# Gate and up products of two thirds of the frames as seven block products

**Profile.** The page is one execution under the profiler, slowest core; times in us unless marked ns, Lnnn a source line. Parts: engine busy times, 40 slices in busy tenths (PEclk is TensorE's granted clock), DMA queues, the critical chain, the costliest instruction groups (busy, mean ns, idle before and its releaser), DMA issues.

```text
span 2911.5 us, 50158 instructions
## 1 busy us (share of the span) xinstructions
PE 2785.5 (96%) x18410; PEld 2596.1 (89%) x18410; DVE 1355.1 (47%) x2465; ACT 1284.0 (44%) x2345; POOL 63.8 (2%) x114
## 2 busy tenths in 40 slices
PE   6899999999999999999989999998999999999998
PEld 4656999899999999999978787887999999999997
DVE  4365555456544543544334343445465444435443
ACT  5455333346434433533345444545464333334333
POOL 0000000000000000000010000000000000000000
PEclk9999999999999999999999999999999999999998
DMA  8476111214445444544321111112134444444444
GB/s 325 144 281 236 37 31 41 91 44 118 136 136 151 139 135 140 151 138 137 121 70 47 47 46 47 47 47 87 46 109 135 134 138 137 135 136 135 137 134 137
DMA packets 521831, 340.72 MB, mean 117 GB/s; under 512 B 36204, under 2 KB 506964, under 8 KB 515124
## 3 DMA queue, kind: packets, MB, share of 16 engines
q1 hardware_dynamic: 514692, 304.77, 34.7%
q0 software_dynamic: 6960, 33.43, 3.3%
HBM read 319.90 MB, written 23.44 MB: 118 GB/s over the span
## 4 chain that ended last, share of the span: by engine, by line
PE 88%; ACT 6%; DVE 3%; issue 2%; ACTq 1%; DMA 0%; DVEq 0%; SPq 0%; POOL 0%
PE psum L815 11%; PE psum L817 11%; PE psum L816 11%; PE psum L805 8%; PE psum L807 7%; PE psum L806 7%; PE psum L1332 6%; PE psum L1334 6%; PE psum L1333 6%; PE psum L980 3%; PE psum L998 3%; PE psum L968 3%; ACT norm_buf L1505 1%; PE psum L911 1%; PE psum L949 1%
## 5 line engine op out<-in xcount | busy, mean ns | idle before, releaser
L2499 DVE TENSOR_TENSOR f_lo<-f_raw,f_hi 128x1024 fp32r<-128x1024 f32 (+1 forms) x400 | 477.3, 1193 | 518.6 <-ACT f_hi L1836 518.6
L815 PE MATMUL psum<-h_hi,f_hi 128*128 128x352 f32 x2048 | 663.1, 324 | 3.1 <-DVE f_lo L2499 3.1
L817 PE MATMUL psum<-h_hi,f_lo 128*128 128x352 f32 x2048 | 657.3, 321 | 0.0
L816 PE MATMUL psum<-h_lo,f_hi 128*128 128x352 f32 x2048 | 656.7, 321 | 0.0
L1836 ACT ACTIVATE f_hi<-f_raw 128x1024 fp32r<-128x1024 f32 (+1 forms) x400 | 410.8, 1027 | 237.9 <-DMA f_raw<-in_w_ffn_down 204.8
L805 PE MATMUL psum<-h_hi,w_hi 128*128 128x352 f32 x1104 | 379.4, 344 | 15.2 <-DVE h_lo L2081 7.1
L815 PEld LDWEIGHTS psum<-h_hi,f_hi 128*128 128x128 f32 x2048 | 384.2, 188 | 6.4 <-issue 6.4
L817 PEld LDWEIGHTS psum<-h_hi,f_lo 128*128 128x128 f32 x2048 | 385.0, 188 | 0.0
L816 PEld LDWEIGHTS psum<-h_lo,f_hi 128*128 128x128 f32 x2048 | 385.0, 188 | 0.0
L807 PE MATMUL psum<-h_hi,w_lo 128*128 128x352 f32 x1104 | 361.3, 327 | 0.0
L806 PE MATMUL psum<-h_lo,w_hi 128*128 128x352 f32 x1104 | 360.9, 327 | 0.0
(11 more groups left out here) (370 smaller groups left out, 3494.9 us busy)
## 6 DMA issues: line engine op xcount, KB each, us to landing
f_raw<-in_w_ffn_gate SPq DMA_DIRECT2D x256, 192.0 KB, 2.6
f_raw<-in_w_ffn_up SPq DMA_DIRECT2D x256, 192.0 KB, 2.7
ada_m<-in_w_ada SPq DMA_DIRECT2D x20, 2048.0 KB, 7.9
f_raw<-in_w_ffn_down SPq DMA_DIRECT2D x192, 192.0 KB, 2.5
f_raw<-in_w_ffn_down SPq DMA_DIRECT2D x240, 128.0 KB, 2.4
f_raw<-in_w_ffn_gate SPq DMA_DIRECT2D x128, 128.0 KB, 2.7
f_raw<-in_w_ffn_up SPq DMA_DIRECT2D x128, 128.0 KB, 2.8
w_raw<-in_w_in_c SPq DMA_DIRECT2D x48, 192.0 KB, 2.6
```

Of the source, the lines that this page charges most:

```text
L815: nc.tensor.matmul(psum[:, b, 0:TW], w[0][:, k], hi[:, k, c], start=k == first, stop=False)
L816: nc.tensor.matmul(psum[:, b, 0:TW], w[0][:, k], lo[:, k, c], start=False, stop=False)
L817: last = nc.tensor.matmul(psum[:, b, 0:TW], w[1][:, k], hi[:, k, c], start=False, stop=k == stop)
L2499: V.tensor_tensor(f_lo[s4][:, 0:kn], f_raw[s4][:, 0:kn], f_hi[s4][:, 0:kn].bitcast(F32), ALU.subtract).then_inc(fw_lo, 1)
```

**Old kernel.**

- time, median of 3 (lowest to highest): 2916.25 us (2915.62 to 2920.41)
- the profiled execution, its span: 2913.09 us, 2911.5 us
- mean granted TensorE clock, share of full: 0.979
- TensorE busy: 2785.5 us, 96% of the span
- VectorE busy: 1355.1 us, 47%
- ScalarE busy: 1284.0 us, 44%
- chain of waits: share of TensorE: 88%
- gate and up products (lines 815 to 817): 2048 seen at each of 3 lines
- down products (lines 1332 to 1334): 1056 at each of 3 lines

**Reference program.**

```python
def swiglu(h, i, W):
    return (jax.nn.silu(h @ W['w_ffn_gate'][i]) * (h @ W['w_ffn_up'][i])) @ W['w_ffn_down'][i]

def trunk(x, c, caches, W):
    for i in range(DEPTH):
        ...
        h = rmsnorm(x, g[2]) * (1 + sc2) + sh2
        x = x + gt2 * rmsnorm(swiglu(h, i, W), g[3])
```

**Modification.** The first third keeps its path. For the second and third thirds the gate and up products of a feature tile form a 2 x 2 block product: gate and up by the two halves of the model width (512 each), times the halves by the two thirds. Eight block products of 4 k tiles become seven (Winograd's form of Strassen's method): sums of weight blocks (S1, S2, S4) and of frame blocks are made by VectorE before they are split, and the seven results are added to gate and up by VectorE in `sums4` and `up_pair`. Each weight is now loaded and split once for the two thirds. The 22 feature tiles go in groups of 7, 7 and 8, each followed by its part of the down products, which VectorE adds up in SBUF. The weight buffers take the room of x, so x is written to memory before, and its thirds come back to other places later; the output is stored from these.

```diff
+HK = KD // 2
+GROUPS = ((0, 7), (7, 14), (14, NFF))
...
+        A11, A12, A21, A22, S1, S2, S4 = range(7)
+        P_BANK = {"P1": 0, "P6": 1, "P2": 2, "P7": 5, "P5": 4, "P4": 3, "P3": 6}
...
+                def load_w(f):
...
+                    for c, s, w, n in ((A11, wg_loaded, wg, 3), (A21, wu_loaded, wu, 6)):
+                        if first > 1:
+                            sp.wait_ge(ws_pe, PRODUCTS * (F - 2) + n)
+                        elif first == 0 and f:
+                            sp.wait_ge(ws_pe, PRODUCTS * (F - 1) + n)
+                        for a in range(2):
+                            sp.dma_start(w_raw4[i][:, c + a].rearrange("p (k n) -> p k n", k=HK), w[:, HK * a:HK * a + HK, 128 * f:128 * f + 128]
+                                         ).then_inc(s[i], 16)
...
+            def product(i, part, hi, lo, name):
+                out = psum[:, P_BANK[name], 0:TW]
+                for k in range(HK):
+                    nc.tensor.matmul(out, w_hi4[i][:, part, k], hi[:, k], start=k == 0, stop=False)
+                    nc.tensor.matmul(out, w_hi4[i][:, part, k], lo[:, k], start=False, stop=False)
+                    op = nc.tensor.matmul(out, w_lo4[i][:, part, k], hi[:, k], start=False, stop=k == HK - 1)
+                op.then_inc(ws_pe, 1)
...
+            def seven(layer, f):
+                F, i = NFF * layer + f, w_slot(f)
+                first = f == GROUPS[group_of(f)][0]
+                block_ = lambda k, tt: (h_hi[:, k:k + HK, tt_cols(tt)], h_lo[:, k:k + HK, tt_cols(tt)])
+                pe.wait_ge(ws_lo, 2 * F + 1)
+                if f == 0:
+                    pe.wait_ge(f_y, 8 * layer + 6)
+                elif first:
+                    pe.wait_ge(dn_y, 48 * layer + 16 * group_of(f) - 1)
+                else:
+                    pe.wait_ge(p1_ok, F)
+                product(i, A11, *block_(0, 1), "P1")
+                first_hook(layer, f, 0)
+                pe.wait_ge(ws_lo, 2 * F + 2)
+                if f == 0:
+                    pe.wait_ge(f_y, 8 * layer + 7)
+                    pe.wait_ge(tc_lo, 4 * layer + 3)
+                else:
+                    pe.wait_ge(u_ok, u_count(F - 1, UC))
+                product(i, S2, *block_(HK, 0), "P6")
+                first_hook(layer, f, 1)
+                if f == 0:
+                    pe.wait_ge(f_y, 8 * layer + 8)
+                product(i, A12, *block_(HK, 1), "P2")
+                if F:
+                    pe.wait_ge(u_ok, u_count(F - 1, UU))
+                product(i, A21, *block_(0, 2), "P7")
+                if F:
+                    pe.wait_ge(u_ok, u_count(F - 1, CC))
+                product(i, S1, *block_(0, 0), "P5")
+                first_hook(layer, f, 2)
+                if f == 0:
+                    pe.wait_ge(tc_lo, 4 * layer + 4)
+                elif first:
+                    pe.wait_ge(dn_y, 48 * layer + 16 * group_of(f))
+                product(i, A22, t4_hi, t4_lo, "P4")
+                if F:
+                    pe.wait_ge(u_ok, u_count(F - 1, LAST_C))
+                product(i, S4, *block_(HK, 2), "P3")
...
-                for tt in range(NTT):
-                    p = 3 * layer + tt
-                    def pair_up(m, tt=tt, p=p):
...
+                for g, (a, b) in enumerate(GROUPS):
+                    for f in range(a, b):
+                        seven(layer, f)
+                    down(layer, g)
...
+            def sum_w(layer, f, part):
+                i = w_slot(f)
+                w = w_raw4[i]
+                if part == 0:
+                    dve.wait_ge(wu_loaded[i], 32 * w_fills(layer, f))
+                    V.tensor_tensor(w[:, S1], w[:, A21], w[:, A22], ALU.add)
+                if part == 1:
+                    dve.wait_ge(wg_loaded[i], 32 * w_fills(layer, f))
+                    dve.drain()
+                    V.tensor_tensor(w[:, A21:S2 + 1:S2 - A21], w[:, A21:S1 + 1:S1 - A21], w[:, A11:A11 + 1].to_broadcast([128, 2, HK * 128]),
+                                    ALU.subtract).then_inc(ws_sum, 1)
+                if part == 2:
+                    dve.drain()
+                    V.tensor_tensor(w[:, S4], w[:, A12], w[:, S2], ALU.subtract).then_inc(ws_sum, 1)
+            def low_w(layer, f, part):
+                i, F = w_slot(f), NFF * layer + f
+                dve.wait_ge(ws_hi, 2 * F + part + 1)
+                c = (slice(0, 4), slice(4, 7))[part]
+                if part == 0:
+                    dve.drain()
+                flat = lambda a: a.rearrange("p b k n -> p b (k n)")
+                V.tensor_tensor(flat(w_lo4[i][:, c]), w_raw4[i][:, c], flat(w_hi4[i][:, c]).bitcast(F32), ALU.subtract).then_inc(ws_lo, 1)
...
+            def sum_t(step):
+                if step == 0:
+                    V.tensor_tensor(norm_buf[:, k0, c0], lo_of(k0, c2), lo_of(k0, c1), ALU.subtract)
+                    V.tensor_tensor(y_mix[:, k0, c0], hi_of(k0, c2), hi_of(k0, c1), ALU.subtract)
...
+                if step == 4:
+                    V.tensor_tensor(t4_tmp[:, :, :], hi_of(k1, c1), hi_of(k1, c0), ALU.subtract)
+                    V.tensor_tensor(t4_raw[:, :, :], lo_of(k1, c1), lo_of(k1, c0), ALU.subtract)
+                    dve.drain()
+                    V.tensor_tensor(t4_raw[:, :, :], t4_raw[:, :, :], t4_tmp[:, :, :], ALU.add).then_inc(tc_raw, 1)
...
+            def low_t(layer, i):
...
+            def low_f(layer, f):
+                F, k = NFF * layer + f, f - GROUPS[group_of(f)][0]
+                dve.wait_ge(fphi_ok, F + 1)
+                V.tensor_tensor(fp_lo[:, k], up_pair[:, :, :], fp_hi[:, k].bitcast(F32), ALU.subtract).then_inc(fplo_ok, 1)
...
+            def last_sum(layer, f):
+                F = NFF * layer + f
+                dve.wait_ge(ws_pe, PRODUCTS * (F + 1))
+                V.tensor_tensor(sums4[:, 2, :], sums4[:, 2, :], bank(P_BANK["P3"], TW), ALU.add).then_inc(u_ok, 1)
+            def gated(layer, f):
+                F = NFF * layer + f
+                dve.wait_ge(g_ok, F + 1)
+                V.tensor_tensor(up_pair[:, :, :], sums4[:, 1:3, :], up_pair[:, :, :], ALU.mult).then_inc(prod_ok, 1)
...
+            def seven(layer, f):
+                F, (a, b) = NFF * layer + f, GROUPS[group_of(f)]
+                more = f < b - 1
+                if f > a:
+                    last_sum(layer, f - 1)
+                if more:
+                    sum_w(layer, f + 1, 0)
+                if f > a:
+                    gated(layer, f - 1)
+                if more:
+                    sum_w(layer, f + 1, 1)
+                    sum_w(layer, f + 1, 2)
+                if f > a:
+                    low_f(layer, f - 1)
+                if f == 0:
+                    mean_square(3 + 4 * layer, 0, 7)
+                dve.wait_ge(ws_pe, PRODUCTS * F + 3)
+                dve.wait_ge(p1_ok, F + 1)
+                V.tensor_tensor(sums4[:, 0:2, :], sums4[:, 3:4, :].to_broadcast([128, 2, TW]), banks2(P_BANK["P6"]), ALU.add).then_inc(u_ok, 1)
+                if f == 0:
+                    diagonals(3 + 4 * layer, 0)
+                if f in (1, 2):
+                    rms_y(3 + 4 * layer, 0, f - 1, 7)
+                if f in (3, 4):
+                    add_y(3 + 4 * layer, 0, f - 3)
+                if more:
+                    low_w(layer, f + 1, 0)
+                else:
+                    low_d(layer, group_of(f), 0)
+                    low_d(layer, group_of(f), 1)
+                dve.wait_ge(ws_pe, PRODUCTS * F + 5)
+                dve.drain()
+                V.tensor_tensor(sums4[:, 2:4, :], sums4[:, 0:1, :].to_broadcast([128, 2, TW]), banks2(P_BANK["P5"]), ALU.add).then_inc(u_ok, 1)
+                if more:
+                    low_w(layer, f + 1, 1)
+                else:
+                    low_d(layer, group_of(f), 2)
+                dve.wait_ge(ws_pe, PRODUCTS * F + 6)
+                dve.drain()
+                V.tensor_tensor(up_pair[:, :, :], sums4[:, 3:4, :].to_broadcast([128, 2, TW]), banks2(P_BANK["P4"]), ALU.add).then_inc(u_ok, 1)
...
+                        if d == 3 * j + 2 and j < 4:
+                            sum_t(j)
+                    if j == 4:
+                        low_t(layer, 0)
+                        low_t(layer, 1)
+                    if j == 5:
+                        low_t(layer, 2)
+                        sum_w(layer, 0, 0)
+                        sum_w(layer, 0, 1)
+                    if j == 6:
+                        sum_w(layer, 0, 2)
+                    if j == 7:
+                        low_w(layer, 0, 0)
+                add_sq(KD - 1)
+                low_w(layer, 0, 1)
+                dve.wait_ge(fp_done, done + 66)
+                sum_t(4)
+                low_t(layer, 3)
+                for g, (a, b) in enumerate(GROUPS):
+                    for f in range(a, b):
+                        seven(layer, f)
+                    down(layer, g)
 
```

(255 more changed lines are left out.)

642 lines of the change are left out of this document (369 added, 273 removed).

**After the run.** Run time went down by 0.64%.

The kernel with the change took 2896.09 us (median; 2892.44 to 2898.61), against 2915.93 us before on the same chip. The ratio is 0.9936, with a 95% interval of 0.9923 to 0.9949: faster by 20 us (0.6%) instead of the 61 forecast, and outside the forecast range.

What follows compares the result with a forecast made beforehand. The prediction took TensorE to bound the feed-forward stage: 83 us saved by 528 fewer products, less 16 us for first-group starts and 6 us for edges and hand-over, gives 61 us, hence 2916 - 61 = 2855 us, range 2833 to 2876.

Steps and rivals of the forecast that it cites:

- the 61 forecast: Whole kernel: net gain of 61 us, from 83 - 16 - 6, giving 2855 us against 2916.
- the forecast range: Whole kernel: predicted time between 2833 and 2876 us, around 2855 us.
- TensorE bounds the stage, and 528 products less are worth 83 us: Feed-forward, second and third thirds: 96 products a block become 84, over 44 blocks in two layers, at 0.157 us each.
- VectorE needs 11.6 us a block and stays below TensorE's 13.2: Seven-product blocks: eleven added VectorE operations take 11.6 us, about 12 with drains, so TensorE stays the bound within a group.
- The strongest way to the other side: Feature blocks: VectorE needs 16 us instead of 12 and sets the pace, about 2978 us; slower given 0.03.
- The loads stay hidden: Weight loads fall from two passes to one, land in about 2.7 us, and so stay hidden.
- 8 us of idle TensorE in each layer at the start of the first group: First group's start: frame sums, next weights' sums and low parts, and first third's norm queue on VectorE; 8 us idle each layer.
- 6 us for the group edges and the hand-over: Group edges and hand-over to the next projection: 6 us more TensorE idle, beyond the 8 us in each layer.

**Why the prediction was wrong.**

**The main cause.** The change removes what it was said to remove, and most of that is given back in a few waits of TensorE at the edges of the new groups. The second and third thirds took 1025.6 us before, with TensorE busy throughout at a granted clock of 1.00; less the 84.1 that the removed products are worth, 941.5 would be left, and they took 997.8. Of these 56.3 us lost, TensorE stood idle for 41.7, and its work took 14.6 longer, with a granted clock of 0.98. ScalarE and VectorE run their work in the order of the program, and at these edges work that TensorE needs next stands behind work that itself waits. Three changes of this order and one fetch put off, with the same computation, brought these two thirds from 998 to 964 us and the kernel from 0.9936 to 0.9814 of the time before (2863.35 against 2918.96 us). The Trainium skill, "Perfetto Trace Analysis", section "Tensor Engine Instruction (MATMUL, LD_WEIGHTS)", says that the queues of these two engines are strictly first in, first out; the trace agrees, with a square that started at 1355.41 us, right behind a split that had waited 2.52 us for its load.

Point by point:

- *TensorE bounds the stage, and 528 products less are worth 83 us.* Right. The seven blocks of the second group, between whose products TensorE never waits, take 93.7 us for 588 products, 0.159 us each, at a granted clock of 1.00; 528 of them are 84 us.
- *VectorE needs 11.6 us a block and stays below TensorE's 13.2.* Right: the means of its eleven operations add up to 11.6 us, and in the second group TensorE is busy all the time, at 13.4 us a block. The strongest way to the other side, VectorE at 16 us a block, did not happen.
- *The loads stay hidden.* Right for the weights of the blocks, 3.1 to 3.3 us to landing. Wrong for the down tiles of the last group: beside the thirds of x that come back from memory they took 8.2 us. With two of the three fetches put off they took 5.6, and the last down products of layer one got 2.4 us shorter; those of layer two stayed at 66.6 us, though their longest load fell from 10.3 to 5.3 us. So the late loads are a part of one wait, not the cause of the loss.
- *8 us of idle TensorE in each layer at the start of the first group, and 6 us for the group edges and the hand-over, 22 us in all.* The first part was near: 6.8 and 6.7 us of waits, plus the half clock behind them. The 6 us for all other edges failed: there TensorE waited 28 us, and nothing was put down for half clock, which makes at least 10 of the 15 us by which its work took longer. Another 12 us lie outside the two thirds (84 - 56 - 12 = 16 us of span): the stretch before the first layer's feed-forward is 4 us longer, the first thirds about 6, the end 2. Parts that are not changed differ by some us from one kernel to the next, and no run isolates these 12 us.

Where the 56 us lie (a stage's excess over its block and down products also holds the products of norms and turned blocks between them, 16 us in all before the change):

- *The start of the first group*, the edge that the prediction did name: 6.8 and 6.7 us of waits, near its 8. A part of it was one place: VectorE stood 3.2 us idle for a root that was needed only later. With that step moved behind the next weights' low part, the waits fell to 3.7 and 4.9 us, and both groups got 3.9 us shorter.
- *The last down products of layer one*, 89.1 us for products that make 61: TensorE waits 8.1 and 7.4 us to sum squares for the next layer's norm. The square for the first stood on ScalarE behind the splits of down tiles with late loads; for the second, the residual sum on VectorE stood behind a split of the next projection's weights. With the norm's steps put first the stage fell from 89.1 to 77.9 us. The prediction gave 6 us to all such edges, in both layers.
- *The first group of layer two*, 28 us over the 93.7 of the second group, of which the start is a part: the output blocks of the first third are turned here, between the products, and a turn needs ScalarE's copy of the one before. Two of them waited, 5.2 us behind both splits of the next weights and 4.7 us behind the splits of three down tiles. With the copies put between the splits the waits fell from 9.9 to 1.7 us and the group from 121.6 to 108.4 us. The prediction did not count this at all: it looked at how much work the engines have in a block, and not at what stands ahead of what in their queues.
- *The half clock.* In the two thirds 77 products of the blocks and down tiles ran at half clock, 0.293 us apart instead of 0.159, which is 10 of the 15 us (77 x 0.134); some products of the norms and of the turned blocks between them ran at it too. With all four changes together 27 did.

Still open with all four changes: the two thirds take 964 us where 942 would be left, and TensorE is idle for 17 of these 23 us (rounded). What the fetch of the first third of x beside the down tiles costs was not tried.

**What to carry to other kernels.**

When a change makes TensorE's work shorter and adds passes, groups or fetches, the sum of busy time says only whether the middle of a group holds. Walk through each edge in every engine's queue: for each step that TensorE needs next, look what stands ahead of it and what that waits for, and put the step first, between long splits if need be. Count with a spell of half clock behind a long wait: here 15 us of longer work came on top of 42 us of waits.

**What the runs showed of the hardware.**

- A wait of TensorE of 5 to 8 us was followed by a lower granted clock. In the kernel with the change, a quiet stretch, the stretch that has the 8.1 us wait, and the one behind it:

```profile
1100.00:1120.00 20.00, 20.00 (x128) 20.00 (x127) 16.27 (x16) 7.28 (x7) 0.00 (x0) 1.00 0.28 81
1340.00:1360.00 20.00, 11.89 (x78) 10.20 (x77) 7.95 (x12) 10.43 (x13) 1.78 (x2) 0.85 0.91 287
1360.00:1380.00 20.00, 20.00 (x119) 19.44 (x116) 8.53 (x16) 8.12 (x15) 0.00 (x0) 0.90 0.00 1
```

  TensorE is busy again from 1358 us on, and from 1360 it makes 119 products in 20 us instead of 128: products ran at 1.2 GHz, 0.293 us apart, until the clock rose to 2.4 GHz. A long wait was not the only case. In the last down products of layer two the clock fell as well (0.97 in the mean), with no wait above 1.2 us; with all four changes the same wait stood there and the clock stayed at 1.00.
- A fetch of 1.4 MB issued by GpSimd held back 256 KB loads issued by SyncE at the same time: 8.2 us to landing, against 3.1 for the same kind of tile with no such fetch beside it, and 5.6 with two of three fetches put off. The Trainium skill, "DMA: Bandwidth & Descriptors", section "Issuing engines are not separate DMA queues", says that transfers run on the same 16 DMA engines and interleave, whichever engine started them; these loads agree.
